# Turning the Fourier batches of a hybrid encoder into interleaved PSUM columns

### What is the reference?

```python
for l in range(DEPTH):
    h = rms_norm(x, norm_mix_g[l])
    q, k, v, z_b, x_c = jnp.split(h @ w_in[l], splits, axis=-1)
    mix_a = neighbourhood_attention(q, k, v, rpb[l])      # 8 heads of 64
    mix_b = spatial_gating(z_b, ...)                      # 256 features
    mix_c = real(fft2(x_c, axes=(positions, channels)))   # 256 features, 4 groups of 64
    mix = head_rms_norm(concatenate([mix_a, mix_b, mix_c]), head_norm_g[l])
    x = x + mix @ w_out[l]
    h = rms_norm(x, norm_ffn_g[l])
    x = x + (silu(h @ w_gate[l]) * (h @ w_up[l])) @ w_down[l]
return rms_norm(x, final_norm_g)
```

### Which lines change?

A batch of `MC` no longer takes 128 rows of four tiles but 64 rows of all eight tiles, in eight transposes, each into every eighth column of the bank. The five unmirrored tiles come from one half of the rows, the three mirrored ones from the other half; between the two TensorE waits for the first group's results by a semaphore, which `spatial` also counts on now. Both copies then read and write 512 columns straight through. The batches of `MB` are as they were.

```diff
-        sp_full, mb_made = sem("sp_full"), sem("mb_made")
+        mixer_full, mb_made = sem("mixer_full"), sem("mb_made")
...
         def batch_out(t, b):
-            k, q = 4 + b // 2, b % 2
-            if b < 4:
-                return t[:, k, half(q)]
-            return t[:, k, :].rearrange("p (c a) -> p a c", a=8)[:, 4 * q:4 * q + 4, :]
+            return t[:, 4 + b // 2, half(b % 2)]
 
         def batch_in(i):
-            bank = B[BATCH_BANK[i]][:, :]
-            return bank if BATCHES[i] < 4 else bank.rearrange("p (a c) -> p a c", a=4)
+            return B[BATCH_BANK[i]][:, :]
...
-                    src = (MB, MC)[b // 4]
                     f, q = divmod(b % 4, 2)
-                    for n in range(4):
-                        a = 4 * q + n
-
-                        turn = IDENT[:, ::-1] if b >= 4 and a > 4 else IDENT[:, :]
-                        mm = nc.tensor.transpose(B[BATCH_BANK[i]][:, n * P:(n + 1) * P],
-                                                 src[:, a, f * P:(f + 1) * P], turn)
-                    mm.then_inc(bt_full, 1)
+                    if b < 4:
+                        for n in range(4):
+                            mm = nc.tensor.transpose(B[BATCH_BANK[i]][:, n * P:(n + 1) * P],
+                                                     MB[:, 4 * q + n, f * P:(f + 1) * P], IDENT[:, :])
+                        mm.then_inc(bt_full, 1)
+                        return
+                    for mirrored, tiles in enumerate((range(5), range(5, 8))):
+                        e = 1 - q if mirrored else q
+                        rows = slice(e * DH, (e + 1) * DH)
+                        turn = IDENT[rows, rows][:, ::-1] if mirrored else IDENT[rows, rows]
+                        if mirrored:
+                            pe.wait_ge(mixer_full, (2 * l + 1) * HB + i + 1)
+                        for a in tiles:
+                            mm = nc.tensor.transpose(
+                                B[BATCH_BANK[i]][:, :].rearrange("p (c a) -> p a c", a=8)[:, a, :],
+                                MC[rows, a, f * P:(f + 1) * P], turn)
+                        mm.then_inc(bt_full if mirrored else mixer_full, 1)
```

More of the change, by code:

```diff
@@ L698, in _ @@
                 load_bias(1)
-                sp.wait_ge(sp_full, l * HB + HB)
+                sp.wait_ge(mixer_full, 2 * l * HB + HB)
                 sp.wait_ge(v_stored, (l + 1) * (8 * 16))
@@ L1756, in _ @@
                         tap(13, h)
-                    dve.wait_ge(sp_full, l * HB + h + 1)
+                    dve.wait_ge(mixer_full, (2 * l) * HB + h + 1)
                     u = UV[:, 0, :, h * DH:(h + 1) * DH]
@@ L2373, in spatial @@
                     nc.tensor.matmul(B[4 + h][:, :].rearrange("p (n d) -> p n d", d=DH), WSP[:, h, :],
-                                     UV[:, 1, :, h * DH:(h + 1) * DH], start=True, stop=True).then_inc(sp_full, 1)
+                                     UV[:, 1, :, h * DH:(h + 1) * DH], start=True, stop=True).then_inc(mixer_full, 1)
                 def scores(i):
```

### Where does the old version spend its time?

The page is one execution under the profiler, slowest core; times in us unless marked ns, Lnnn a source line. Parts: engine busy times, 40 slices in busy tenths (PEclk is TensorE's granted clock), DMA queues, the critical chain, the costliest instruction groups (busy, mean ns, idle before and its releaser), DMA issues.

```text
span 2003.6 us, 28816 instructions
## 1 busy us (share of the span) xinstructions
PE 1981.0 (99%) x10528; PEld 1647.7 (82%) x10528; DVE 1529.5 (76%) x2511; ACT 896.6 (45%) x1611; POOL 220.9 (11%) x156
## 2 busy tenths in 40 slices
PE   8999999999999999999999999999999999999998
PEld 7887788888888888888898877888888888888887
DVE  8847874799777777787777488567997777778877
ACT  6453873443333333444544549535333333344443
POOL 1221453100000000000013123530000000000000
PEclk9999999999999999999999999999999999999999
DMA  7965743124332338533478668431343233293333
GB/s 246 216 168 149 233 158 119 43 100 170 130 110 90 106 110 289 172 100 95 118 217 198 157 159 245 138 105 58 132 158 116 90 106 109 100 342 99 95 100 122
DMA packets 130988, 288.91 MB, mean 144 GB/s; under 512 B 12960, under 2 KB 17952, under 8 KB 130592
## 3 DMA queue, kind: packets, MB, share of 16 engines
q1 hardware_dynamic: 107584, 241.97, 36.7%
q0 software_dynamic: 10880, 20.97, 6.2%
q10 hardware_dynamic: 12384, 24.12, 3.3%
HBM read 227.77 MB, written 59.24 MB: 143 GB/s over the span
## 4 chain that ended last, share of the span: by engine, by line
PE 90%; DVE 5%; ACT 2%; issue 2%; DMA 1%; SPq 0%; DVEq 0%; ACTq 0%
PE bank L2245 28%; PE bank L2247 27%; PE bank L2246 27%; PE bank L2466 2%; PE bank L2394 1%; PE bank L2543 1%; DMA v_band<-v_scratch 1%; DVE s_lo L1484 1%; DVE t_lo L1909 0%; PE bank L2357 0%; PE bank L2481 0%; PE bank L2488 0%; DMA x_res<-in_x 0%; PE bank L2373 0%; ACT s_hi L992 0%
## 5 line engine op out<-in xcount | busy, mean ns | idle before, releaser
L2245 PE MATMUL bank<-t_hi,s_hi 128*128 128x512 f32 (+1 forms) x1336 | 516.9, 387 | 0.8 <-DVE hid_cu L2022 0.5
L2246 PE MATMUL bank<-t_lo,s_hi 128*128 128x512 f32 (+1 forms) x1336 | 516.3, 386 | 0.0
L2247 PE MATMUL bank<-t_hi,s_lo 128*128 128x512 f32 (+1 forms) x1336 | 516.3, 386 | 0.0
L2245 PEld LDWEIGHTS bank<-t_hi,s_hi 128*128 128x128 f32 x1336 | 250.9, 188 | 52.6 <-DVE hid_cu L2022 1.3
L2246 PEld LDWEIGHTS bank<-t_lo,s_hi 128*128 128x128 f32 x1336 | 250.9, 188 | 50.9
L2247 PEld LDWEIGHTS bank<-t_hi,s_lo 128*128 128x128 f32 x1336 | 250.9, 188 | 50.8
L2245 PE MATMUL bank<-b_hi,s_hi 128*128 128x512 f32 x528 | 206.0, 390 | 0.2
L2247 PE MATMUL bank<-b_hi,s_lo 128*128 128x512 f32 x528 | 205.4, 389 | 0.0
L2246 PE MATMUL bank<-b_lo,s_hi 128*128 128x512 f32 x528 | 205.4, 389 | 0.0
L992 ACT ACTIVATE s_hi<-w_u 128x512 fp32r<-128x512 f32 x142 | 89.9, 633 | 232.9 <-PE bank L2247 175.4
L992 ACT ACTIVATE s_hi<-w_down 128x512 fp32r<-128x512 f32 x154 | 97.7, 634 | 200.2 <-PE bank L2247 199.5
(11 more groups left out here) (296 smaller groups left out, 3709.9 us busy)
## 6 DMA issues: line engine op xcount, KB each, us to landing
w_raw<-in_win SPq DMA_DIRECT2D x51, 512.0 KB, 5.8
w_g<-in_wg SPq DMA_DIRECT2D x44, 512.0 KB, 3.5
w_u<-in_wu SPq DMA_DIRECT2D x44, 512.0 KB, 4.4
t_raw<-hidden_t SPq DMA_DIRECT2D x88, 256.0 KB, 2.6
w_raw<-in_win POOLq DMA_DIRECT2D x40, 512.0 KB, 6.6
t_raw<-hidden_b SPq DMA_DIRECT2D x66, 256.0 KB, 2.6
hidden_b<-hid_g SPq DMA_DIRECT2D x60, 256.0 KB, 2.0
hidden_t<-hid_x SPq DMA_DIRECT2D x44, 256.0 KB, 2.0
```

The source lines that it names most:

```text
L2245: nc.tensor.matmul(bank, lh, rh, start=start, stop=False, skip_group_check=reopened)
L2246: nc.tensor.matmul(bank, lh, rl, start=False, stop=False, skip_group_check=reopened)
L2247: return nc.tensor.matmul(bank, ll, rh, start=False, stop=stop, skip_group_check=reopened)
```

### How fast was the old version?

| | |
|---|---|
| median of 3 runs | 2004.48 us (2004.42 to 2004.9) |
| the profiled execution | 2005.44 us, span 2003.6 us |
| TensorE busy | 1981.0 us (99%) |
| VectorE busy | 1529.5 us (76%) |
| ScalarE busy | 896.6 us (45%) |
| chain that ended last | TensorE 90%, VectorE 5%, ScalarE 2% |

### What did the forecast say?

TensorE was taken as the chain until about 206 us, then ScalarE with two whole copies. Per layer, +1.2 us on TensorE against 1.1 us from copies; twice +0.1 us gave 2004.7 us, range 2002.4 to 2007.0.

### Faster or slower?

The edit hardly moved the run time (+0.14%).

The changed kernel takes 2007.36 us (median of 21 runs, 2006.38 to 2011.13) against 2004.91 us for the kernel before on the same chip (21 runs, 2004.42 to 2005.53): ratio 1.0014, 95% interval 1.0008 to 1.002. It is 2.45 us slower. The profiled execution took 2007.72 us, its span is 2005.9 us.

The account below looks back on a forecast made before the run.

Parts of the forecast that it names:

- ended its sum at 222 us: Attention start, about 200 to 222 us and again 1190 to 1212 us: the change acts there, +0.1 us a layer.
- TensorE's longer turns, +1.2 us: Attention start, each layer: eight 64-row transposes and a drain replace four, 0.9 us for batches 0 and 1, 0.3 for batch 2.
- The faster copies giving back 1.1 us: Fourier copies at each layer's attention start: straight access saves at most 1.6 us, of which perhaps 1.1 reaches the end.
- TensorE waiting in order for GpSimd's gating tile: Attention start: TensorE's in-order wait for the normalised gating tile keeps part of the copies' 1.6 us from the end.
- Batch 3 mostly fits into TensorE's idle time: Last changed batch of each layer: its longer turn, about 0.45 us more, mostly falls where TensorE idles.
- The strongest way to slower: Turns of all eight batches: 110 ns transposes and half-microsecond drain add 0.95 us each, 2012 us; chance of slower 0.08.

### Why was the prediction wrong?

The forecast was 2004.7 us, no change, with 2007.0 us as the upper end; the change took 2007.36 us against 2004.91 us. The ratio, 1.0014, lies within the 0.2% to which a chance of 0.87 was given, but not for the reasons given: most of the loss came from a place that the sum did not contain.

The main cause of the slowdown is not in the changed lines. About 1.6 of the 2.45 us is TensorE starving around 1236 us, in layer 1's attention. The change adds 64 instructions to TensorE's stream by then, which moves the edges of its 256-instruction blocks (two stops of the trace lie 256 records apart, and the code comes in packets of 16 KB, one a block). One edge then falls so that the next block, behind 4 MB of residual in the DMA engines, comes too late, and TensorE stops for 0.86 us in the middle of a group of transposes without a wait. It goes on 1.35 us after the end of the block's packet; in the kernel before, the packet had ended 1.84 us ahead of the edge. Shown three ways: with 192 idle instructions hidden in the changed kernel, so that the edges stood where they had been, it took 0.89 us more than the kernel before and not 2.45 (2005.71 against 2004.82 us), and the stop was gone; with the residual's loads moved behind the value rows it stood only 0.83 us above the kernel before with the same edit; the kernel before, with nothing but 64 idle instructions hidden in it, took 1.18 us more and had the stop at the same place. The prediction had no term for this: it ended its sum at 222 us and took the untouched rest of the program to stay as long as it was. That is the step that failed.

Of the 1.6 us, 1.18 is what moved edges cost by themselves. The other 0.4 us fits the value rows, for which the profiled execution of the change waited 1.11 us at 1239 us and the one with its edges put back 0.34 us. A third profile of the changed kernel, with 192 idle instructions early in it, has no wait for them in layer 1. Whether the change makes these rows late or chance does was not separated.

The remaining 0.8 to 0.9 us (0.98 us by the two stretches from the last gating product to the last turn, 0.50 and 0.48 us) is the part that was forecast, as 0.2 us. Its terms, for one layer:

- TensorE's longer turns, +1.2 us: 0.9 for batches 0 and 1, 0.3 for batch 2. Right: the turn of batch 0 went from 0.44 to 0.91 us on the chain, +0.47 where 0.45 was estimated (batch 1 from 0.59 to 0.76 us, and the first matmul after each of the two holds the chain for 0.42 to 0.43 us instead of 0.23). The first probabilities are turned in two steps, one ahead of batch 2 and one behind it. The first began 9.68 us after the last gating product before the change and 10.72 us after it with the change, +1.04 us; the second 10.80 us (196.84 to 207.64 us) and 12.05 us (196.11 to 208.16 us), +1.25 us.
- The faster copies giving back 1.1 us. Too much: the stretch grew by 0.48 to 0.50 us, so they gave back some 0.75, the cost of batch 3's turn taken off. The copies themselves shrank as forecast, to 0.67 and 0.74 us.
- The reason given for what they would lose, TensorE waiting in order for GpSimd's gating tile, did not hold. No wait for GpSimd is left in TensorE's trace after. The chain from 208.7 to 211.4 us is TensorE alone: its longer turns used up the idle time that the copies freed.
- "Batch 3 mostly fits into TensorE's idle time" was wrong: its turn stands on the chain, with 0.74 us at 210.19 us. What of that reaches the end was not measured by itself.

The strongest way to slower that was named, strided transposes at 110 ns apiece and a drain of half a microsecond, and with it 2012 us, did not come: a whole turn of eight, with its drain, held the chain for 0.76 to 0.91 us where that way needed 1.4. The change is slower, but not by that mechanism.

### What carries over to other kernels?

When a program is unrolled and its engine is nearly always busy, count the instructions that a change adds, and look for gaps without a named releaser ("issue") in later stages, above all where a large load keeps the DMA engines full: a difference of one or two microseconds may belong to the place of the code and not to the edit. The test is cheap: hide as many satisfied waits as bring the edges back, or put the same number into the old kernel. Making a stage's copies faster pays only up to the idle time of the engine that is next on the chain, and this change had filled that itself.

### What did the runs show of the hardware that was not expected?

- TensorE can stop for lack of code in straight-line code: 0.86 us in the change and in the kernel before with hidden waits, 1.14 us in the kernel before with waits at the start, each time at record 14017 of its stream. The five stops of this kind in layer 1 ended 1.35 to 1.45 us after the end of a 16 KB packet of code, and no block of the eight traces began sooner than 1.34 us after the end of its packet. The packet started to move 6.5 us after the edge before, with the residual's load ahead of it, against 2.7 us with that load out of the way. That the fetch stands behind the data in the DMA engines is inferred from these times.
- Satisfied waits are not always free: 192 of them, half before the first product and half among the first ones, put off everything after by some 4 us, while 192 among running products left the changed kernel 0.89 us above the kernel before, about what its turns cost without them (0.83 us with the residual later).
- Transposes of 64 x 64 that write every eighth column of a PSUM bank started 61 to 64 ns after one another, behind the first of a group (five took 0.32 us at 204.64 us). The Trainium skill, SBUF — State Buffer, section Door 1: The DMA port swizzle, says in its note on cachelines that a pattern that is not contiguous in PSUM slows matmuls significantly; this trace shows nothing of it: the transposes of the same size into straight columns at 1235.08 us, which alternate between two halves of the rows, started 61 to 63 ns after one another in each half, behind the first.
